# Key/value projection from high and low parts, and a new order of the last recurrent blocks, in a hybrid decoder trunk

## The diff under test

The key and value product becomes three float32r products: ScalarE makes high parts of the weights (once) and of every block, GpSimd subtracts for the low parts, and GpSimd now also interleaves this with the norms. The causal mask is made later, behind the last key product. The short row's rounds, VectorE's joins and scans get other places; the gates of the last block go behind the first attention unit on TensorE, and their use on ScalarE and VectorE behind units 1 and 2. The turned probabilities of the short units lie in the buffers of the mask and of the short row's search.

```diff
-LAST_SCANS = (6, 7)
+LAST_SCANS = (5, 6, 7)
 HALF_BITS = 16
-ROUNDS_AHEAD = 2
-ROUNDS_AT = [(0, 1, 1), (2, 2, 2), (1, 2, 1), (1, 2, 1), (1, 2, 1), (1, 2, 1), (1, 2, 1)]
-
-
-
-BETWEEN = [(9, 0, None), (14, 1, 0), (15, "halves", None), (18, 2, 1), (22, 3, 2), (26, 4, 3), (31, 5, 4)]
+ROUNDS_AHEAD = (2, 3)
+ROUNDS_AT = [(0, 0, 1, 2), (1, 1, 2, 1), (1, 1, 1, 0), (0, 2, 1, 2), (1, 1, 1, 1), (1, 1, 1, 1), (1, 1, 1, 0)]
+
+
+
+BETWEEN = [(11, 0, None), (18, 1, 0), (18, "halves", None), (22, 2, 1), (26, 3, 2), (30, 4, 3), (31, None, None)]
...
+RG_LAST_GATES, RG_LAST_ROOTS = 0, 2
...
-        probT = [area_c[:, 2048 * i:2048 * (i + 1)] for i in (0, 1)]
         w_kv_t = area_d[:, 0:2560].rearrange("p (k n) -> p k n", k=KT)
+        kv_halves = [(0, causal_parts[:, 0:960]), (960, ring_parts[:, NRAW % RING, 0:960]),
+                     (1920, hits_short_parts[:, 0:KV_N]), (2240, area_d_parts[:, 6400:6400 + KV_N])]
+        kv_high_at = [dst[:, KV_N * i:KV_N * (i + 1)] for _, dst in kv_halves for i in range(dst.shape[1] // KV_N)]
+        kv_low_at = [area_d_parts[:, KV_N * i:KV_N * (i + 1)] for i in range(KT)]
+        h_halves = [area_a[:, 1024 * i:1024 * (i + 1)] for i in range(4)]
+        h_high_at = [area_l_parts[:, 1024 * i:1024 * (i + 1)] for i in range(4)]
+        h_low_at = [short_low_parts[:, :], decay_twice_parts[:, :], scores_parts[:, 0:1024], scores_parts[:, 1024:2048]]
...
+        probT = [[causal[:, :], short_low[:, :]], [area_c[:, 2048 * i:2048 * (i + 1)] for i in (0, 1)]]
...
+        def gate_bank(b, kind):
+
+            return bank[(4 if b < NB - 1 else 2) + kind]
...
+            def norm_tile(n):
+
+                pool.wait_ge(aggr_done, n + 1)
+                norm(n, slice(n % 4, n % 4 + 1))
+
+            def low_weights():
+
+                for i, (at, high) in enumerate(kv_halves):
+                    pool.wait_ge(kv_high, i + 1)
+                    n = high.shape[1]
+                    pool.tensor_tensor(area_d_parts[:, at:at + n], area_d[:, at:at + n], high.bitcast(f32), ALU.subtract
+                                       ).then_inc(kv_low, 1)
+
+            def low_block(b):
+
+                for i in (0, 1):
+                    at = 2 * (b % 2) + i
+                    pool.wait_ge(h_high, 2 * b + i + 1)
+                    pool.tensor_tensor(h_low_at[at], h_halves[at], h_high_at[at].bitcast(f32), ALU.subtract
+                                       ).then_inc(h_low, 1)
+
+            for n in range(R * 2):
+                norm_tile(n)
+            low_weights()
+            for n in range(R * 2, R * 3):
+                norm_tile(n)
+            low_block(0)
+            for b in range(NB):
+                if b + 2 < NB:
+                    for n in (R * (b + 3), R * (b + 3) + 1):
+                        norm_tile(n)
+                if b + 1 < NB:
+                    low_block(b + 1)
+
+            pool.wait_ge(kv_ready, TILES)
...
-            for n in range(GT):
-                pool.wait_ge(aggr_done, n + 1)
-                norm(n, slice(n % 4, n % 4 + 1))
...
-            for b in range(NB + 2):
+            for b in range(NB):
                 if b >= 2:
                     spread_of(b - 2)
                     inputs_of(b - 2)
-                if 1 <= b <= NB:
+                if b:
                     decay(b - 1)
-                if b < NB:
-                    conv(b)
+                conv(b)
+            spread_of(NB - 2)
+            decay(NB - 1)
+            spread_of(NB - 1)
+            inputs_of(NB - 2)
+            inputs_of(NB - 1)
...
+                    if k % 2:
+                        at = 2 * (b % 2) + k // 2
+                        if b == 0 and k == 1:
+                            act.wait_ge(qi_ready, 2 * R)
+                        act.wait_ge(*h_consumed(b, k - 1))
+                        act.wait_ge(*h_consumed(b, k))
+                        act.activation(h_high_at[at], h_halves[at], ACT.Copy).then_inc(h_high, 1)
...
+            act.wait_ge(kv_loaded, 16)
+            for at, high_part in kv_halves:
+                act.activation(high_part, area_d[:, at:at + high_part.shape[1]], ACT.Copy).then_inc(kv_high, 1)
...
-            for b in range(NB + 1):
-                rounds = ROUNDS_AT[b] if b < len(ROUNDS_AT) else (0, 0, 0)
+            for b in range(NB):
+                rounds = ROUNDS_AT[b] if b < len(ROUNDS_AT) else (0, 0, 0, 0)
                 if b == 0:
                     for n in range(2):
                         s5b_taken(n)
-                        short_rounds(ROUNDS_AHEAD)
+                        short_rounds(ROUNDS_AHEAD[n])
                     s5b_taken(2)
                 if b >= 2:
                     root_of(b - 2)
-                if b < NB:
-                    xr_taken(b, 0)
+                xr_taken(b, 0)
                 if b:
                     gates_of(b - 1)
-                if b < NB:
-                    xr_taken(b, 1)
                 short_rounds(rounds[0])
+                xr_taken(b, 1)
+                short_rounds(rounds[1])
                 if b == 0:
                     act.wait_ge(gate_arg, 3)
                     act.activation(gelu_t, gelu_t, ACT.Tanh, scale=GELU_K).then_inc(gate_tanh, 1)
                     s5b_taken(3)
                 if b:
                     decays_of(b - 1)
-                if b < NB:
-                    u_taken(b, 0)
-                    short_rounds(rounds[1])
-                    u_taken(b, 1)
-                    short_rounds(rounds[2])
+                u_taken(b, 0)
+                short_rounds(rounds[2])
+                u_taken(b, 1)
+                short_rounds(rounds[3])
...
-            root_of(NB - 1)
-
-            act.wait_ge(u_moved, 16 * 16)
+
             every = slice(0, OWN)
             turned_o = o_turned.rearrange("p (j q) -> p j q", j=4)
             for u, (r, _) in enumerate(UNITS):
                 if u >= 2:
                     act.wait_ge(pv_done, u // 2)
+                if u == HEADS:
+                    act.wait_ge(u_moved, 16 * 16)
                 for i, (a, n) in enumerate(pieces(WIDTH[r])):
                     if i == JOBS_OF[r] // 2 and u + 1 < len(UNITS):
                         exponentials(u + 1)
-                    take(("prob", u, i), probT[u % 2][:, a:a + n], tbank[TURN["prob", u, i] % 2][:, 0:n])
+                    take(("prob", u, i), probT[r][u % 2][:, a:a + n], tbank[TURN["prob", u, i] % 2][:, 0:n])
+                if u == RG_LAST_GATES + 1:
+                    gates_of(NB - 1)
+                    decays_of(NB - 1)
+                if u == RG_LAST_ROOTS:
+                    root_of(NB - 2)
+                    root_of(NB - 1)
...
+            join_gate(5)
+            scan(4)
             dve.wait_ge(short_found, 1)
             for stage in range(CHOICE):
                 choose(0, stage)
             picked(dve.tensor_tensor(score[0][:, 0:8], score[0][:, 0:8], pad_big[:, :], ALU.add))
             join_gate(6)
-            scan(5)
...
-            join_gate(7)
             logits(1)
             for u in range(len(UNITS)):
                 if u + 2 < len(UNITS):
                     logits(u + 2)
+                if u == RG_LAST_ROOTS:
+                    join_gate(7)
...
-            pe.wait_ge(kv_loaded, 16)
+            pe.wait_ge(kv_low, len(kv_halves))
...
-                for k in (2, 3):
-                    pe.wait_ge(*h_consumed(b, k))
+                pe.wait_ge(h_low, 2 * b + 2)
                 for g in (2 * b, 2 * b + 1):
                     if g >= 2:
                         pe.wait_ge(rope_summed, 2 * R + g - 1)
                         pe.wait_ge(v_taken, g - 1)
                     for k in range(KT):
-                        at = (g % 2) * P
-                        ins = whole(bank[g % 2][:, 0:320], hT[b % 2][:, k, at:at + P], w_kv_t[:, k, :], k == 0, k == KT - 1)
+                        half, at = 2 * (b % 2) + k // 4, OWN * (k % 4) + P * (g % 2)
+                        _, ins = product(bank[g % 2][:, 0:KV_N], [t[half][:, at:at + P] for t in (h_high_at, h_low_at)],
+                                         [t[k] for t in (kv_high_at, kv_low_at)], k == 0, k == KT - 1)
...
-                    pe.wait_ge(gates_taken, 2 * NB)
+                    pe.wait_ge(gates_taken, 2 * (NB - 1))
...
-                if u == 0:
-                    gates(NB - 1)
...
+                if u == RG_LAST_GATES:
+                    pe.wait_ge(feat_taken, 4 * NB)
+                    gates(NB - 1)
                 if u == S5_AT:
                     pe.wait_ge(u_moved, 16 * 16)
+                    pe.wait_ge(gates_taken, 2 * NB)
```

More of the change, by code:

```diff
@@ L195, in trunk_kernel @@
         vals = sb("vals", [P, TILES, P])
-        scores = sb("scores", [P, 3072])
-        ring = sb("ring", [P, RING, CH])
+        scores, scores_parts = sb_pair("scores", [P, 3072])
+        ring, ring_parts = sb_pair("ring", [P, RING, CH])
         own_hT = sb("own_hT", [P, KT, OWN])
@@ L202, in trunk_kernel @@
```

(20 more changed lines are left out.)

## The computation

```python
h = layer_norm(x, ln_emb_g, ln_emb_b)
proj = h @ w_in[i]
u_s5, x_rg, g_rg, q, k, v, qi, ki, wi = jnp.split(proj, pts, axis=-1)
...
r = jax.nn.sigmoid(jnp.einsum('blhi,hij->blhj', xb, wa).reshape(bsz, L, D_RG) + ba)
ig = jax.nn.sigmoid(jnp.einsum('blhi,hij->blhj', xb, wx).reshape(bsz, L, D_RG) + bx)
log_a = -RG_C * r.astype(jnp.float32) * jax.nn.softplus(-lam.astype(jnp.float32))
a = jnp.exp(log_a)
mult = jnp.sqrt(-jnp.expm1(2.0 * log_a))
bvals = mult * (ig * xc).astype(jnp.float32)
_, h = lax.associative_scan(_real_linear_combine, (a, bvals), axis=1)
...
rel = jax.nn.relu(jnp.einsum('bthd,bsd->bths', qib, ki).astype(jnp.float32))
score = jnp.einsum('bths,bth->bts', rel, wib.astype(jnp.float32)) * idx_scale
_, idx = lax.top_k(score, top)
...
logits = jnp.einsum('btgrd,btkgd->btgrk', qb, k_sel).astype(jnp.float32) * att_scale
probs = jax.nn.softmax(logits, axis=-1).astype(v.dtype)
o = jnp.einsum('btgrk,btkgd->btgrd', probs, v_sel)
```

## Where the time went without the edit

| | |
|---|---|
| time, median of 3 | 777.16 us (774.85 to 793.4) |
| profiled execution | 780.63 us; span of its slowest core 778.8 us |
| busy over the span | TensorE 692.6, VectorE 464.1, ScalarE 377.8, GpSimd 364.3 us |
| 80 to 180 us, sum of five 20 us windows | TensorE 91.8, VectorE 80.8, ScalarE 28.3, GpSimd 9.8 us |
| 300 to 360 us, sum of three windows | TensorE 57.8, VectorE 58.3, ScalarE 51.0, GpSimd 47.4 us |
| GpSimd subtraction of 128x1024 (line 668) | 2.40 us each |
| ScalarE copy of 128x1024 to float32r (line 906) | 1.05 us each |
| VectorE scan of 128x256 (line 1322), 360 to 412 us | 1.06 us each |

### Profiler output for the unedited kernel

One profiled execution on the slowest core, in us unless ns is written; L12 is line 12 of the kernel. 1 busy time (PEld: TensorE's weight loads), 2 busy tenths in 40 slices (PEclk: granted clock), 3 DMA queues, 4 the chain that ended last, 5 costly groups with the idle time before them and its releaser, 6 DMA issues.

```text
span 778.8 us, 9127 instructions; the slowest of 8 cores (771.1 to 778.8 us)
## 1 busy us (share of the span) xinstructions
PE 692.6 (89%) x3236; PEld 549.9 (71%) x3236; DVE 464.1 (60%) x842; ACT 377.8 (49%) x668; POOL 364.3 (47%) x339
## 2 busy tenths in 40 slices
PE   3998998899989999998387898789799999999994
PEld 2655765667868888886265676677677888888883
DVE  5866688878998669999778776424412111111114
ACT  3132423316765888886363345633644334443441
POOL 3111121100014577889704333514357688888883
PEclk9887887788878888999579999999999999999998
DMA  8834453153001111110402000158445455555501
GB/s 268 308 109 109 156 164 113 55 162 109 0 1 55 54 55 55 55 55 15 94 1 81 1 1 1 39 141 285 165 136 185 145 189 189 189 186 192 189 27 55
DMA packets 22493, 85.46 MB, mean 110 GB/s; under 512 B 2608, under 2 KB 5040, under 8 KB 19760
## 3 DMA queue, kind: packets, MB, share of 16 engines
q1 hardware_dynamic: 22448, 84.88, 33.8%
HBM read 73.33 MB, written 9.44 MB: 106 GB/s over the span
## 4 chain that ended last, share of the span: by engine, by line
PE 64%; DVE 13%; POOL 11%; ACT 5%; issue 4%; DMA 2%; POOLq 0%; SPq 0%; DVEq 0%; ACTq 0%
PE bank L1603 26%; PE bank L1594 9%; PE bank L1596 9%; PE bank L1595 9%; PE bank L1569 5%; PE bank L1690 3%; POOL area_d L559 2%; PE bank L1743 2%; DVE stats L1017 2%; POOL rstd L508 1%; DMA scores<-in_p_own 1%; POOL area_l_parts L668 1%; POOL area_d L581 1%; POOL decay_twice L609 1%; ACT area_b L915 1%
## 5 line engine op out<-in xcount | busy, mean ns | idle before, releaser
L1603 PE MATMUL bank<-area_a,area_b 128*128 128x256 f32 x512 | 126.7, 413 | 0.0
L1603 PEld LDWEIGHTS bank<-area_a,area_b 128*128 128x128 f32 x512 | 107.0, 210 | 17.2
L668 POOL TENSOR_TENSOR area_l_parts<-area_b,area_l_parts 128x1024 fp32r<-128x1024 f32 x36 | 85.5, 2400 | 31.6 <-ACT area_l_parts L906 31.6
L668 POOL TENSOR_TENSOR area_l_parts<-area_c,area_l_parts 128x1024 fp32r<-128x1024 f32 x34 | 81.7, 2430 | 21.4 <-ACT area_l_parts L906 21.4
L1603 PE MATMUL bank<-area_d,area_a 128*128 128x320 f32 x256 | 87.4, 505 | 0.0
L1594 PE MATMUL bank<-area_l_parts,keys_parts 128*128 128x512 f32 x208 | 83.0, 399 | 4.0 <-DVE area_l_parts L1436 2.6
L1596 PE MATMUL bank<-area_l_parts,keys_parts 128*128 128x512 f32 x208 | 81.6, 392 | 0.0
L1595 PE MATMUL bank<-area_l_parts,keys_parts 128*128 128x512 f32 x208 | 81.6, 392 | 0.0
L1278 DVE TENSOR_SCALAR_CACHE_REDUCE hits_long<-scores,cand_i 128x2048 f16<-128x2048 f32 x31 | 72.7, 2346 | 1.0
L1603 PEld LDWEIGHTS bank<-area_d,area_a 128*128 128x128 f32 x256 | 56.2, 225 | 24.2 <-issue 0.6
L1523 DVE SCALAR_TENSOR_TENSOR area_d<-area_d,bank 128x256 f32<-128x256 f32 x22 | 9.3, 421 | 101.1 <-ACT area_d L991 101.0
(11 more groups left out here) (316 smaller groups left out, 1489.9 us busy)
## 6 DMA issues: line engine op xcount, KB each, us to landing
area_b<-in_ffn_w_up SPq DMA_DIRECT2D x22, 512.0 KB, 3.6
area_c<-in_ffn_w_up SPq DMA_DIRECT2D x22, 512.0 KB, 3.5
area_b<-in_x_seq SPq DMA_DIRECT2D x16, 512.0 KB, 8.2
h_spill<-area_a SPq DMA_DIRECT2D x8, 1024.0 KB, 6.0
area_a<-h_spill SPq DMA_DIRECT2D x8, 1024.0 KB, 5.8
area_b<-in_ffn_w_down SPq DMA_DIRECT2D x12, 512.0 KB, 3.2
area_c<-in_ffn_w_down SPq DMA_DIRECT2D x10, 512.0 KB, 3.4
ring<-in_w_out SPq DMA_DIRECT2D x8, 512.0 KB, 5.2
```

What stands on the lines that cost most here:

```text
L668: pool.tensor_tensor(low, ring_of(m)[0], high.bitcast(f32), ALU.subtract).then_inc(split_low, 1)
L1603: return pe.matmul(dst, left, right, start=start, stop=stop)
```

## On the chip

Slower: a run takes 3.5% more time than it did.

The changed kernel takes 801.85 us (median of 4, 800.55 to 804.76) where the kernel before took 776.0 us: a ratio of 1.0347, 95% interval 1.0303 to 1.039. It is slower, outside the range of the prediction. On the chips of the experiments single dies were granted a lower clock in most executions of either kernel, so those runs are compared by stages, by cores of like clock, and by the fastest core of each execution.

A forecast was written before the change was run, and what follows sets the result against it. Two stretches were taken to decide: key and value, with TensorE and VectorE close and VectorE nearly full, and the second, with VectorE idle waiting for gates. 777 - 10 - 12 + 4 = 759 us, range 746 to 773 us.

The forecast's parts named there:

- The cheaper product saves TensorE 0.164 us on each of 128: Key and value stretch: three float32r products take 0.49 us against 0.656 us for one float32 product, 21 us of TensorE.
- Of these 21 us some 10 shorten the span: Key and value stretch: VectorE is nearly full; its 12.8 us of waiting for TensorE is about what can be won; 10 us taken.
- The subtractions fall on GpSimd, which is mostly idle: Key and value stretch: added copies (1.05 us) and subtractions (2.40 us) fall on ScalarE and GpSimd, mostly idle.
- The strongest way to end slower: Key and value blocks: subtractions on each block's path, 4.8 us for each of 8, about 794 us; slower by over 2%: 0.06.
- 12 us from the features and the search: Second stretch: VectorE's 12.4 us idle needn't wait for gates, first attention unit starts 10 to 20 us earlier; 12 us counted.
- 4 us back in attention: Attention: the join of block 7 and the scan of block 5 move to where VectorE is busy, costing 4 us.

The follow-up runs named there:

- key and value part alone: The kernel before with only the changed kernel's key and value stage: 804.73 us over six executions, +22.8 us against before on the fastest cores.
- new order alone: The changed kernel with the key and value stage as before, the new places kept: 769.0 and 771.8 us in the two shortest of four executions.
- the first four runs: New order alone, key and value part alone, low parts nobody waits for, no low parts: fastest cores 759.7, 779.8, 783.8, 758.1 us; kernel before there 757.0 us.

## Review

### Why the prediction was wrong

The prediction was 759 us: 777 us, less 10 us in the key and value stretch, less 12 us in the features and the search, and 4 us back in attention. The measured time is 801.85 us against 776.0 us, a ratio of 1.0347.

**The main cause.** GpSimd's sixteen subtractions of 128x1024, which make the low parts of the blocks, stop VectorE while it sets the pace. With the subtractions kept but their results unused, so that no product waits for them, the fastest cores took 783.8 us; with the subtractions and the waits for them left out, and nothing else changed, 758.1 us; and the kernel before took 757.0 us. VectorE's busy time went from 494 to 469 us between the two, its normalisations of 128x1024 from 1.70 to 0.81 us each, its sums of 128x384 from 1.08 to 0.59 us. The index scores started at 200.2 us in the one and at 174.9 us in the other (core 0 of each). With each subtraction cut into four pieces of the same total data they started at 188.8 us, and half of the loss was gone (13.7 us over before, instead of 26.2): the VectorE instruction stands still until the GpSimd instruction beside it has ended.

The Trainium skill states such a rule on its page "SBUF — State Buffer", section "Who interferes with whom": VectorE and GpSimd share one pair of ports under an exclusive lock; a VectorE operation in a 2-port mode contends with GpSimd, and one with two SBUF inputs with a GpSimd operation that reads SBUF; whichever starts first holds the pair for its whole instruction and the other blocks fully, while a VectorE operation with at most one SBUF input outside those modes does not contend. The traces agree: the sums (two SBUF inputs) and the normalisations grew, the products that read PSUM stayed at 0.36 us and the statistics at 0.68 us. That the normalisation runs in a 2-port mode is inferred; what the traces show is that it takes 0.81 us for 1024 columns, where an operation on two SBUF operands takes 1.23 us.

**Step by step.**

- *The cheaper product saves TensorE 0.164 us on each of 128.* Right: a group of eight such products, 24 float32r products in all, takes about 4.0 us in the changed trace at a clock of 0.81 (the first starts at 100.78 us, the last at 104.66 us), where eight float32 products took 5.25 us.
- *Of these 21 us some 10 shorten the span, since VectorE had waited 12.8 us for TensorE.* This step failed, and by itself: with the subtractions left out the index scores started at 174.9 to 181.1 us on the eight cores, against 174.3 to 181.2 us with the old product and the same new order. On core 0 VectorE's waits for the products fell only from 7.1 to 3.2 us, it was busy for 2.7 us more, and TensorE's waits for VectorE's rotations rose from 16.9 to 22.2 us. VectorE sets the pace, and its waits were no chain that a faster product undoes: in place of 10 us some 1 us was won.
- *The subtractions fall on GpSimd, which is mostly idle, so they cost nothing.* This is the step that turned the sign. The idle time was real (9.8 us busy of 100), but an instruction there isn't free for VectorE. With the key and value part alone the fastest cores took 22.8 us more than before. The trace of the kernel before held a small case of it, the other way round (start us, us):

```profile
114.11 0.81 DVE L1032 TENSOR_SCALAR area_b<-area_b,mv,rstd 128x1024 f32<-128x1024 f32 x1 [0.85 <-POOL rstd L508]
...
113.50 0.57 POOL L508 TENSOR_TENSOR rstd<-var_eps,neg_half 128x1 f32<-128x1 f32 x1
...
114.35 0.98 POOL L508 TENSOR_TENSOR rstd<-var_eps,neg_half 128x1 f32<-128x1 f32 x1
```

GpSimd's operation of 128x1 takes 0.57 us, and 0.98 us where it starts while VectorE's normalisation is running.
- *The strongest way to end slower: the next product waits for the subtractions.* The price named, 794 us, is near the result by luck, for the mechanism isn't it: with the wait taken away the index scores still started at 198 to 201 us.
- *12 us from the features and the search, since VectorE no longer waits for gates and the first attention unit starts before the last block's gates.* Right in size where the clock is as in the profile that it was read from: at 0.84 the new order alone took 192.3 us for this stretch, before 205.7 us at 0.85. VectorE's 8.9 us of waiting for gates are gone; but of the 12.4 us of idle time that the prediction put down to gates, 4.5 us were a wait for ScalarE's search for the short row. How the gain divides among the moved pieces wasn't tried. At a clock of 0.92 to 0.93 the old order needed 194.3 to 197.5 us and the new 192.6 to 193.2 us: with TensorE faster, only 1 to 5 us were left to gain.
- *4 us back in attention.* Undersized: at a clock of 0.94 to 0.95 attention took 145.9 us in the old order and 152.0 to 154.7 us in the new, some 7 us. With the new order alone VectorE's busy time there rose by 4.9 us (91.7 to 96.6, core 4). Which of the moved pieces costs the rest wasn't tried.

Sum of the fastest cores: key and value part 22.8 us, new order 2.7 us, together 25.5, against 26.2 us measured for the whole change on such cores (782.8 against 756.6 us, a ratio of 1.035).

That the slowest cores of the first measurement give the same ratio is partly luck. There the second stretch was 8 to 16 us shorter than in the kernel before, whose cores all had a clock of 0.84 or 0.85 in it; and four of the eight cores took 5 to 12 us longer for attention than the other four, at clocks of 0.79 and 0.85 against 0.94 to 0.96. The same kernel run again had 0.93 to 0.94 there on all cores; what lowered the clock in the first measurement stays open.

### What to carry to other kernels

Before work is given to an idle GpSimd, look at what VectorE does at that time: here a sum of two SBUF operands took 1.93 in place of 0.56 us and a normalisation of 1024 columns 2.84 in place of 0.81 us, because each stood still until the GpSimd instruction beside it had ended. If VectorE sets the pace there, estimate the price by the total length of the new instructions (here sixteen of 2.4 us, 38 us, of which 25 us were lost), or keep those instructions short. And a saving on an engine that waits as well as being waited for counts only once the other engine has been shown to have room (8 us less work on TensorE gave 1 us); and a gain read at a low granted clock may be small at a higher one (here 13 us at 0.84, and 1 to 5 us at 0.92).

### What the runs showed of the hardware that was not expected

TensorE pays twice for a wait. In the changed kernel it stood still for 7.2 to 7.4 us in three of the blocks; its granted clock fell to the lower level during the wait, and was still there when the work went on (stretches of one block: us, length, then busy us of TensorE, its weight loads, VectorE, ScalarE and GpSimd, granted clock, DMA share, GB/s):

```profile
105.00:112.00 7.00, 0.00 (x0) 0.00 (x0) 5.88 (x5) 0.66 (x2) 6.80 (x5) 0.61 0.45 152
112.00:117.00 5.00, 4.64 (x21) 4.65 (x22) 4.67 (x9) 3.33 (x7) 0.00 (x0) 0.50 0.00 0
117.00:120.50 3.50, 3.50 (x21) 3.50 (x21) 3.36 (x7) 3.20 (x6) 0.00 (x0) 0.75 0.18 73
```

It ran for 5 us at 0.50, that is 1.2 GHz, before the clock rose again. Away from such waits the clock was 0.81 up to 180 us, as in the kernel before, whose longest wait for VectorE in the blocks was 3.5 us; its mean was 0.78, that of the changed kernel 0.71. On the chip of the first four runs the same mean was 0.90 with the float32 product, 0.84 with the subtractions left out, and 0.80 with them (core 0 of each).

The contention goes both ways: a subtraction of 128x1024 took 2.36 us where it had started before the normalisation, and the next one, which started at 126.32 us while the held normalisation was still running (to 126.91 us), took 2.79 us. Two subtractions that no normalisation met took 2.43 and 2.37 us. Cut into four pieces, between which a normalisation could run, one subtraction took 3.54 us.
